# Lending more dead areas to the landed weights of a two-layer trunk, and turning the memory earlier

## The chip, the cores and the metric

The kernel runs on the 8 cores of one Trainium2 chip, every core with the same program on its own part of the tokens, and no core waits for another. The metric is the device time of the slowest core in microseconds. Engines are called by their rows' names: PE is TensorE, DVE VectorE, ACT ScalarE, POOL GpSimd, SP the queue that issues nearly all transfers.

## The reference

```python
memn = rmsnorm(mem, norm_mem)
for l in range(DEPTH):                 # DEPTH = 2, D_MODEL = 1024, 512 tokens, 256 memory tokens
    h = rmsnorm(x, norm_mix[l])
    if l % 2 == 0:                     # layer 0
        z = h @ even_w_in[e]
        q, fz, iv, g, ga, gg = jnp.split(z, EVEN_SPLITS, axis=-1)      # each 512 wide
        o_a = hgrn2_mixer(q, fz, iv, g, lb_all[e], hgrn_out_norm[e])   # 4 heads, gated recurrence
        o_b = conformer_conv(ga, gg, conv_w[e], conv_b[e], conv_ln_g[e], conv_ln_b[e])  # 31 taps
        mix = jnp.concatenate([o_a, o_b], axis=-1) @ even_w_out[e]
    else:                              # layer 1
        mix = swa_sink_attention(h, ...)
    x = x + mix
    x = x + memory_cross_attention(rmsnorm(x, norm_xattn[l]), memn, ...)
    x = x + swiglu_ffn(rmsnorm(x, norm_ffn[l]), ffn_w_in[l], ffn_w_out[l])
return rmsnorm(x, norm_final)
```

Everything is fp32. Of 512 tokens a core owns 64, but layer 0's recurrence and its keys need all tokens up to them, so `fz` and `iv` are computed for four groups of 128 tokens, the last of which (group 3, `OWN`) holds the core's own.

## The kernel before, in words

**Weights.** All weights come from memory once, as a stream of 128 units of 1 MB (4 K-tiles of 128 rows by 512 columns; a few have half). SP issues their transfers in the order of use. The names in that order are `fz`, `ga`, `gg`, `q`, `iv`, `g` (the input projection; units 0 to 13), `K00`, `K01`, `V00` (memory keys and the first half of the values, 14 to 19), `EO0`, `EO1` (output projection, 20 to 23), `XQ0*` (24 to 27), `V01` (28, 29), `XO00`, `XO01` (30 to 33), `FI0_n` (FFN in, 34 to 55), `FO0*` (56 to 67) and from 68 on the layer-1 weights. A unit lands in a slot of SBUF. Six slots are `w_raw` (0 to 5); eight pair slots serve only from unit 68 on; nine more (14 to 22, `w_extra` in the rows) are areas that another tensor needs for a while and that are lent when it is dead: KEY_SLOT 14, VALUE_SLOT 15, two ROWS_SLOTS 16 and 17, two XT_SLOTS 18 and 19, MEMORY_SLOT 20 and two ATTENDED_SLOTS 21 and 22. `plan_slots` gives every unit the slot that comes free first by a key, and the event that SP must wait for before it issues the unit's transfer. SP issues in order, so one late event holds back all that is behind it. It also waits until the unit 12 places earlier has landed.

**Layer 0's products are split.** ACT writes the upper part of each landed unit (`split_hi`, L413, to `w_hi`), DVE the rest (`split_lo`, L419, to `w_lo`), into a ring of four pairs, and PE runs three matmuls per tile, L581 to L583, or L576 to L578 for the feature-major memory keys. So a slot of a unit before 68 comes free when DVE has split it. From unit 68 on PE reads the landed weights directly (L600, L603, L618), and the slot is free when PE has used it.

**Other work** is written out by hand, each engine in its own order. DVE carries most of the vector work of layer 0: the gates, the 31 convolution taps of each of four channel tiles (`conv_taps`, L1520, 124 rows of work), `past_key` (L1533), the level scores of the recurrence (`level_product` L1554, `level_take` L1566). The memory tokens are turned by PE (`mem_turn`, L536 from mem_tok), copied by ACT with the norm's gain (`mem_hi`, to `m_hi`, L1056) and their rest is taken by DVE (`mem_lo`, L1472, to `m_lo`). `mem_turn(2)` and `(3)` reuse the PSUM banks of `(0)` and `(1)`, and wait for their `m_lo`. Later a full-precision sum of both, `m_full` (L1733), is made for the layer-1 products, after which `m_hi` and `m_lo` are dead. The row statistics of the tokens go over ACT's squares (L1079), DVE's x_ms (L1447), a GpSimd power (L1878) and DVE's x_half (L1449) to the signal x_rstd, for which ACT waits before it reads the first product of gates.

## Time and profile before

| | us |
|---|---|
| Runs | 505.41, 521.54, 573.31 (median 521.54) |
| Profiled execution, its own time | 505.02 |
| Its span (slowest core, 4) | 503.3 |
| Spans of the 8 cores | 499.3 to 503.3 |
| PE busy | 453.8 (90%) |
| DVE busy | 279.5 (56%) |
| ACT busy | 231.5 (46%) |
| Bytes moved | 140.04 MB, mean 278 GB/s |

The profiled execution agrees with the lowest of the three runs. The span runs from a core's first to its last instruction; the time is 1.7 us longer. In the forty slices of the page a slice is 12.6 us. PE is near full in nearly every slice, DVE is full from slice 1 to 12 (12 to 160 us) and nearly idle from 350 us on, and the DMA row shows three low places, at 75 to 100, 114 to 150 and 201 to 214 us, with full slices from there to the end.

### The profile page before, as it was taken

To read this page: it belongs to the slowest core of one execution; us is meant where nothing else is said; L and a number is where in the kernel's file an instruction comes from. 1 tells how busy PE (TensorE), PEld (TensorE's weight loads), DVE (VectorE), ACT (ScalarE), POOL (GpSimd) and SP (SyncE) were. 2 spreads that over 40 slices of the span, in tenths; PEclk is the share of its full clock that TensorE was granted. 3 is DMA by queue.
4 is the path that set the end of the run, shared out by engine and by line. 5 is a ranking of instruction groups with operands and counts; after the bars stand their busy time and mean duration, and the time that the engine had idled before them with its cause. 6 is when DMAs were issued, how large, how long until landed. Compare 5 with 4: busy or idle time off the path is not lost.

```text
span 503.3 us, 7686 instructions; the slowest of 8 cores (499.3 to 503.3 us)
## 1 busy us (share of the span) xinstructions
PE 453.8 (90%) x2651; PEld 342.1 (68%) x2651; DVE 279.5 (56%) x396; ACT 231.5 (46%) x318; POOL 22.2 (4%) x26
## 2 busy tenths in 40 slices
PE   0899999949999899999899999998999999999963
PEld 0787877739997678886788888644559646665632
DVE  1737999996997887398999978104110021000001
ACT  2669777364245686479777865104101011211000
POOL 0000003201301000000000000100000000000000
PEclk9999999987999999999999999999999999999999
DMA  7999991596428899389999999999999999999981
GB/s 191 313 290 332 317 327 64 90 317 202 169 85 240 268 295 337 113 245 316 336 337 335 334 281 321 338 338 333 335 342 327 337 328 339 335 332 339 333 285 35
DMA packets 21828, 140.04 MB, mean 278 GB/s; under 512 B 2464, under 2 KB 3360, under 8 KB 6048
## 3 DMA queue, kind: packets, MB, share of 16 engines
q1 hardware_dynamic: 21792, 139.57, 85.6%
q8 instruction: 22, 0.36, 0.3%
...
## 4 chain that ended last, share of the span: by engine, by line
PE 63%; DVE 13%; issue 9%; DMA 8%; ACT 4%; SPq 2%; DVEq 0%; POOLq 0%; ACTq 0%
PE gemm_ps L600 11%; PE gemm_ps L581 10%; PE gemm_ps L583 10%; PE gemm_ps L582 10%; PE gemm_ps L603 6%; DMA w_raw<-in_stream 6%; DVE w_lo L419 4%; DVE arena L1520 3%; PE gemm_ps L618 3%; PE aux_ps L536 3%; SPq L481 2%; DMA xt_raw<-in_x_feat 1%; PE aux_ps L886 1%; PE aux_ps L734 1%; PE gemm_ps L577 1%
## 5 line engine op out<-in xcount | busy, mean ns | idle before, releaser
L419 DVE TENSOR_TENSOR w_lo<-w_raw,w_hi 128x2048 fp32r<-128x2048 f32 (+1 forms) x46 | 99.0, 2169 | 13.2 <-ACT w_hi L413 13.0
L413 ACT ACTIVATE w_hi<-w_raw 128x2048 fp32r<-128x2048 f32 (+1 forms) x46 | 82.4, 1819 | 6.3 <-PE gemm_ps L583 4.3
L581 PE MATMUL gemm_ps<-w_hi,xt_hi 128*128 128x512 f32 x112 | 46.3, 413 | 15.7 <-DVE w_lo L419 15.7
L581 PE MATMUL gemm_ps<-w_hi,a_hi 128*128 128x512 f32 x136 | 55.0, 405 | 2.9 <-DVE a_lo L1619 2.0
L583 PE MATMUL gemm_ps<-w_hi,a_lo 128*128 128x512 f32 x136 | 53.2, 391 | 0.0
L582 PE MATMUL gemm_ps<-w_lo,a_hi 128*128 128x512 f32 x136 | 53.1, 390 | 0.0
L419 DVE TENSOR_TENSOR w_lo<-w_extra,w_hi 128x2048 fp32r<-128x2048 f32 (+1 forms) x22 | 49.2, 2238 | 4.8 <-ACT w_hi L413 4.0
L583 PE MATMUL gemm_ps<-w_hi,xt_lo 128*128 128x512 f32 x112 | 44.6, 398 | 0.0
L582 PE MATMUL gemm_ps<-w_lo,xt_hi 128*128 128x512 f32 x112 | 44.6, 398 | 0.0
L413 ACT ACTIVATE w_hi<-w_extra 128x2048 fp32r<-128x2048 f32 (+1 forms) x22 | 41.2, 1876 | 3.4 <-PE gemm_ps L583 3.3
L1520 DVE SCALAR_TENSOR_TENSOR arena<-arena,vec 128x128 f32<-128x128 f32 x120 | 37.3, 386 | 0.0
L600 PE MATMUL gemm_ps<-w_pairs,a_full 128*64 128x256 f32 x320 | 36.9, 382 | 0.0
L581 PEld LDWEIGHTS gemm_ps<-w_hi,xt_hi 128*128 128x128 f32 x112 | 21.7, 194 | 21.8 <-issue 17.5
L581 PEld LDWEIGHTS gemm_ps<-w_hi,a_hi 128*128 128x128 f32 x136 | 25.5, 188 | 10.8 <-issue 6.0
L1878 POOL TENSOR_TENSOR stat<-stat,minus_half 128x1 f32<-128x1 f32 (+2 forms) x11 | 11.2, 1016 | 437.5 <-DVE stat L1678 172.3
L600 PEld LDWEIGHTS gemm_ps<-w_pairs,a_full 128*64 128x64 f32 x320 | 22.3, 137 | 11.2 <-issue 0.5
L583 PEld LDWEIGHTS gemm_ps<-w_hi,a_lo 128*128 128x128 f32 x136 | 25.5, 188 | 5.6
L582 PEld LDWEIGHTS gemm_ps<-w_lo,a_hi 128*128 128x128 f32 x136 | 25.6, 188 | 4.7
L1056 ACT ACTIVATE arena<-aux_ps 128x512 f32<-128x512 f32 (+1 forms) x17 | 8.3, 507 | 41.9 <-PE aux_ps L536 32.6
L536 PEld LDWEIGHTS aux_ps<-ident,arena 128*128 128x128 f32 x103 | 12.4, 140 | 20.6 <-issue 18.6
L536 PE MATMUL aux_ps<-ident,arena 128*128 128x128 f32 x103 | 19.2, 282 | 7.6 <-DVE arena L1775 2.5
L582 PEld LDWEIGHTS gemm_ps<-w_lo,xt_hi 128*128 128x128 f32 x112 | 21.8, 194 | 4.8 <-issue 0.5
...
## 6 DMA issues: line engine op xcount, KB each, us to landing
w_raw<-in_stream SPq DMA_DIRECT2D x63, 1024.0 KB, 17.7
w_extra<-in_stream SPq DMA_DIRECT2D x33, 1024.0 KB, 15.0
w_pairs<-in_stream SPq DMA_DIRECT2D x24, 1024.0 KB, 31.1
...
arena<-in_x_tok SPq DMA_DIRECT2D x2, 1024.0 KB, 17.1
mem_tok<-in_mem SPq DMA_DIRECT2D x1, 1024.0 KB, 16.4
...
```

The source lines that it names most:

```text
L413: nc.scalar.activation(w_hi[:, pair, 0:kt], home(u)[:, 0:kt], ACT.Copy).then_inc(w_hi_ready, 1)
L419: nc.vector.tensor_tensor(w_lo[:, pair, 0:kt], home(u)[:, 0:kt], w_hi[:, pair, 0:kt].bitcast(F32), ALU.subtract).then_inc(w_lo_ready, 1)
L481: sp.dma_start(home(u)[:, 0:kt], src).then_inc(w_landed[u % LANDINGS], 16)
L536: return nc.tensor.transpose(o, i_, ident[:, :] if idn is None else idn)
L581: nc.tensor.matmul(o, hi(k), w_hi[:, slot, n], start=first, stop=False)
L582: nc.tensor.matmul(o, hi(k), w_lo[:, slot, n], start=False, stop=False)
L583: mm = nc.tensor.matmul(o, lo(k), w_hi[:, slot, n], start=False, stop=last)
L600: mm = nc.tensor.matmul(bank[CHUNK * b:CHUNK * b + CHUNK, 0:256], src(k), w[:, folded(b)], start=first, stop=last)
L603: mm = nc.tensor.matmul(bank[:, :], src(k), w, start=first, stop=last)
L618: mm = nc.tensor.matmul(bank[:, c * P + b * CHUNK:c * P + b * CHUNK + CHUNK], w[:, 2 * b + d, c * P:c * P + P], y_qt[:, t:t + CHUNK], star ...
L1520: ins = stt(conv_y[:, c], u, w, conv_y[:, c], ALU.mult, ALU.add)
L1878: tt(dst, src, minus_half[:, 0:n], ALU.pow).then_inc(s(signal), 1)
```

## The change

It changes four kinds of places, all but the first in the order of work; the amount of work stays the same.

- **Slots.** KEY_SLOT enters the plan at unit 12 (after the state's product, `state_ps`), VALUE_SLOT with the ROWS_SLOTS (after the outputs and the convolution), both only up to unit 38; the ATTENDED_SLOTS are lent from `V01` on, one after the scores and one after the attended product; MEMORY_SLOT from `XO00` on, where DVE now also makes `m_full`.
- **SP's order.** Half of the tokens, then `lb`, then `ga`'s first unit, then the other half and `ga`'s second unit; `V00`'s units ahead of the three late rows.
- **ACT and DVE, early.** Squares of two groups only ahead of the `lb` steps; x_ms and x_half behind them.
- **PE, ACT and DVE, around the memory keys.** `mem_turn(0)` and `(1)` stand inside the product of `iv`, group 3, and `mem_turn(2)` and `(3)` ahead of `g`; copies, splits, taps and level products follow. `XO01`'s splits move ahead of the attended values' rests.

```diff
-            run(name, i)
+            if (name, i) == ("iv", OWN):
+                run(name, i, (0,))
+                run(name, i, (1,))
+            else:
+                run(name, i)
...
-    free += [(CHUNKS["K00"].units[1] + 0.2, slot, ("outputs", None), LAST_LATE_ROWS) for slot in ROWS_SLOTS]
-    free += [(CHUNKS["FI0_1"].units[-1], MEMORY_SLOT, ("memory", None), len(UNITS))]
-    free += [(CHUNKS["XO00"].units[0], slot, ("attended", None), FIRST_DIRECT) for slot in ATTENDED_SLOTS]
+    free += [(CHUNKS["iv"].units[1] + 0.7, KEY_SLOT, ("state", None), LAST_LOW_ROWS)]
+    free += [(CHUNKS["K00"].units[1] + 0.2, slot, ("outputs", None), until)
+             for slot, until in zip((VALUE_SLOT, *ROWS_SLOTS), (LAST_LOW_ROWS, LAST_LATE_ROWS, LAST_LATE_ROWS))]
+    free += [(CHUNKS["V01"].units[n] + 0.2, slot, (event, None), FIRST_DIRECT)
+             for n, (slot, event) in enumerate(zip(ATTENDED_SLOTS, ("scores", "attended")))]
+    free += [(CHUNKS["XO00"].units[0] + 0.2, MEMORY_SLOT, ("memory", None), len(UNITS))]
...
+                elif kind == "state":
+                    sp.wait_ge(s("state_ps"), 1)
...
+                elif kind == "scores":
+                    sp.wait_ge(s("xs_ps"), 2)
...
-            row(lb_rows[:, 0], a["lb"], "lb_landed")
-            units("ga", "gg")
+                if half == 0:
+                    row(lb_rows[:, 0], a["lb"], "lb_landed")
+                unit(CHUNKS["ga"].units[half])
...
-            units("g", "V00")
+            units("g", "EO0")
             sp.wait_ge(s("decay_ps"), 3)
             for n, name in enumerate(("out_norm", "ln_g", "ln_b")):
                 row(late_rows[:, n], a[name], "late_rows_landed")
-            units("V00", "EO0")
...
-            gemm("iv", 3, x_group(OWN))
+            gemm("iv", OWN, x_group(OWN), units=(0,))
+            mem_turn(0)
+            mem_turn(1)
+            gemm("iv", OWN, x_group(OWN), units=(1,))
...
             level(-1)
-            mem_turn(0)
-            mem_turn(1)
-            gemm("g", 0, x_group(OWN))
             mem_turn(2)
             mem_turn(3)
+            gemm("g", 0, x_group(OWN))
...
-            for g in range(GROUPS):
-                act.wait_ge(s(f"x_tok_landed{g // 2}"), 16)
...
+            token_squares(0)
             act.wait_ge(s("lb_vector"), 1)
...
+            token_squares(1)
             act.wait_ge(s("x_rstd"), 1)
...
+            gate_input(0)
             hi_through("ga")
-            for g in range(GROUPS):
+            for g in range(1, GROUPS):
                 gate_input(g)
...
-            value(3)
             mem_hi(0)
             mem_hi(1)
+            hi_through("K00", 0)
+            value(3)
...
             hi_through("K00")
+            mem_hi(2)
+            mem_hi(3)
+            level(0)
             bank = wait_done(act, "g")
...
-            mem_hi(2)
-            mem_hi(3)
-            level(0)
             level(1)
...
-            dve.wait_ge(s("x_squared"), GROUPS)
-            ts(x_ms, x_ss, 1.0 / D, EPS, ALU.mult, ALU.add).then_inc(s("x_ms"), 1)
-            dve.wait_ge(s("x_root"), 1)
-            ts(x_half, x_rstd, 0.5, None, ALU.mult)
-            ts(q_scale, x_rstd[:, OWN:OWN + 1], P ** -0.5, None, ALU.mult).then_inc(s("x_rstd"), 1)
...
             ts(half_rest, row, 0.5, None, ALU.mult).then_inc(s("lb_vector"), 1)
+            dve.wait_ge(s("x_squared"), GROUPS)
+            ts(x_ms, x_ss, 1.0 / D, EPS, ALU.mult, ALU.add).then_inc(s("x_ms"), 1)
+            dve.wait_ge(s("x_root"), 1)
+            ts(x_half, x_rstd, 0.5, None, ALU.mult)
+            ts(q_scale, x_rstd[:, OWN:OWN + 1], P ** -0.5, None, ALU.mult).then_inc(s("x_rstd"), 1)
             lo_through("ga")
...
             past_key(2)
-            conv_taps(13, 20)
-            dve.wait_ge(s("qe_exp"), 1)
-            dve.wait_ge(s("qt_ready"), 1)
-            tt(qe_t, qe_t, q_t, ALU.mult).then_inc(s("qe_ready"), 1)
             mem_lo(0)
             mem_lo(1)
+            conv_taps(13, 15)
...
-            lo_through("K00")
+            lo_through("K00", 0)
             level_take(-1)
             mem_lo(2)
             mem_lo(3)
+            lo_through("K00")
+            level_product(0)
+            conv_taps(15, 20)
...
-                    if n == 1:
-                        tt(m_full[:, :, :], m_hi[:, :, :].bitcast(F32), m_lo[:, :, :].bitcast(F32),
-                           ALU.add).then_inc(s("m_whole"), 1)
...
-            attended_lo()
             lo_through("XO01", 0)
+            attended_lo(0)
+            attended_lo(1)
             lo_through("XO01", 1)
+            tt(m_full[:, :, :], m_hi[:, :, :].bitcast(F32), m_lo[:, :, :].bitcast(F32),
+               ALU.add).then_inc(s("m_whole"), 1)
             residual("XO0", 0)
```

How the order reads now. First DVE between the last `past_key` (L1533 before, L1552 after) and the level products (L1554 before, L1570 after). The other names are L1520 taps (now L1539), L1472 `mem_lo` (L1491), L419 `split_lo` (L426), L1562 the first `level_take` (L1578), L1543 the product for `qe` (L1593), L1574 the gate (L1596). Before:

```order
L1533 TENSOR_TENSOR arena<-arena,scratch 128x512 x2
L1520 SCALAR_TENSOR_TENSOR arena<-arena,vec 128x128 x28
L1543 TENSOR_TENSOR arena<-arena 128x512
L1472 SCALAR_TENSOR_TENSOR m_lo<-aux_ps,vec,m_hi 128x256 x4
L419 TENSOR_TENSOR w_lo<-w_raw,w_hi 128x2048 x2
L1562 TENSOR_TENSOR arena<-aux_ps,ident 128x512
L1472 SCALAR_TENSOR_TENSOR m_lo<-aux_ps,vec,m_hi 128x256 x4
L1574 SCALAR_TENSOR_TENSOR arena<-arena 128x512
L1554 TENSOR_TENSOR scratch<-scratch,arena 128x4x64 x2
L1554 TENSOR_TENSOR scratch<-scratch,arena 128x8x32 x2
L1554 TENSOR_TENSOR scratch<-scratch,arena 128x16x16 x2
L1566 COPY_PREDICATED arena<-lev_mask,aux_ps 128x512
```

And of the changed kernel:

```order
L1552 TENSOR_TENSOR arena<-arena,scratch 128x512 x2
L1491 SCALAR_TENSOR_TENSOR m_lo<-aux_ps,vec,m_hi 128x256 x4
L1539 SCALAR_TENSOR_TENSOR arena<-arena,vec 128x128 x8
L426 TENSOR_TENSOR w_lo<-w_raw,w_hi 128x2048
L1578 TENSOR_TENSOR arena<-aux_ps,ident 128x512
L1491 SCALAR_TENSOR_TENSOR m_lo<-aux_ps,vec,m_hi 128x256 x4
L426 TENSOR_TENSOR w_lo<-w_raw,w_hi 128x2048
L1570 TENSOR_TENSOR scratch<-scratch,arena 128x4x64 x2
L1539 SCALAR_TENSOR_TENSOR arena<-arena,vec 128x128 x20
L1593 TENSOR_TENSOR arena<-arena 128x512
L1596 SCALAR_TENSOR_TENSOR arena<-arena 128x512
L1570 TENSOR_TENSOR scratch<-scratch,arena 128x8x32 x2
```

The memory's rests now stand right behind `past_key`, 20 of the 28 taps went behind the second split of `K00` and the first level product.

Second, ACT ahead of the first gates: L1079 squares (now L1093), L1082 to L1087 the `lb` steps (L1098 to L1103), L413 `split_hi` (L420), L1056 from gemm_ps the gate inputs (L1068). Before:

```order
L1079 ACTIVATE arena,stat<-arena 128x1024 x4
L1082 ACTIVATE arena<-arena 128x512
L1084 ACTIVATE arena<-arena 128x512
L413 ACTIVATE w_hi<-w_raw 128x2048
L1087 ACTIVATE arena<-arena 128x512
L413 ACTIVATE w_hi<-w_raw 128x2048
L1056 ACTIVATE arena<-gemm_ps,stat 128x512 x4
L413 ACTIVATE w_hi<-w_raw 128x2048
```

And of the changed kernel:

```order
L1093 ACTIVATE arena,stat<-arena 128x1024 x2
L1098 ACTIVATE arena<-arena 128x512
L1100 ACTIVATE arena<-arena 128x512
L420 ACTIVATE w_hi<-w_raw 128x2048
L1103 ACTIVATE arena<-arena 128x512
L1093 ACTIVATE arena,stat<-arena 128x1024 x2
L1068 ACTIVATE arena<-gemm_ps,stat 128x512
L420 ACTIVATE w_hi<-w_raw 128x2048
L1068 ACTIVATE arena<-gemm_ps,stat 128x512 x3
L420 ACTIVATE w_hi<-w_raw 128x2048
```

Two of the four squares moved behind the split of `ga`'s first unit and the `lb` steps, and one gate input ahead of the split of its second.

Third, SP behind the memory tokens: L481 (now L492) is a unit, L489 (L500) the late rows, L513 (L524) the own tokens; w_extra_54 is KEY_SLOT, _56 and _57 the ROWS_SLOTS, _58 and _59 the XT_SLOTS. Before:

```order
L481 DMA w_raw<-in_stream 128x2048 x6
L489 DMA arena<-in_out_norm 128x512
L489 DMA arena<-in_ln_g 128x512
L489 DMA arena<-in_ln_b 128x512
L481 DMA w_raw<-in_stream 128x2048 x2
L513 DMA x<-in_x_tok 128x1024
L481 DMA w_extra_58<-in_stream 128x2048
L481 DMA w_extra_59<-in_stream 128x2048
L481 DMA w_raw<-in_stream 128x2048 x5
L481 DMA w_extra_56<-in_stream 128x2048
L481 DMA w_extra_57<-in_stream 128x2048
```

And of the changed kernel:

```order
L492 DMA w_raw<-in_stream 128x2048 x8
L500 DMA arena<-in_out_norm 128x512
L500 DMA arena<-in_ln_g 128x512
L500 DMA arena<-in_ln_b 128x512
L524 DMA x<-in_x_tok 128x1024
L492 DMA w_extra_58<-in_stream 128x2048
L492 DMA w_extra_59<-in_stream 128x2048
L492 DMA w_raw<-in_stream 128x2048 x2
L492 DMA w_extra_54<-in_stream 128x2048
L492 DMA w_raw<-in_stream 128x2048 x3
L492 DMA w_extra_55<-in_stream 128x2048
```

The two units of `V00` moved ahead of the three rows, and KEY_SLOT and VALUE_SLOT (w_extra_55) take unit 24 and unit 28, which `w_raw` and the rows' slots took before.

## Rows read from the trace of the kernel before

**Rows 1.** The page, parts 2 and 4: DMA share in 40 slices, shares of the chain that ended last.

```profile
DMA  7999991596428899389999999999999999999981
...
PE 63%; DVE 13%; issue 9%; DMA 8%; ACT 4%; SPq 2%; DVEq 0%; POOLq 0%; ACTq 0%
```

**Rows 2.** Each core's span and mean granted TensorE clock: cores 2 and 4.

```profile
core 2: 502.6 us, clock 0.979
...
core 4: 503.3 us, clock 0.987
```

**Rows 3.** Waits, core 2 from 470 us on: total us, times, longest us.

```profile
PE gemm_ps L600 <- DMA w_extra<-in_stream: 1.5, 2, 1.0
...
PE gemm_ps L600 <- DMA w_raw<-in_stream: 0.5, 1, 0.5
```

**Rows 4.** Waits, core 4 from 470 us on.

```profile
PE gemm_ps L600 <- DMA w_extra<-in_stream: 2.9, 3, 1.4
...
PE gemm_ps L600 <- DMA w_raw<-in_stream: 2.5, 2, 2.0
```

**Rows 5.** Busy table, core 4: stretch, its us, busy by engine, PE clock, DMA share, GB/s.

```profile
75.00:100.00 25.00, 25.00 (x117) 19.11 (x116) 24.82 (x67) 14.24 (x20) 8.19 (x4) 1.00 0.34 77
```

**Rows 6.** Timeline of SP's queue, core 2: start us, us, engine, line, operation, count.

```profile
94.64 0.88 SPq L481 DMA_DIRECT2D w_raw<-in_stream  x2
```

**Rows 7.** DMA issues of 0.4 us, cores 4 (124.2) and 2 (245.2): KB, us to landing.

```profile
w_raw<-in_stream SPq DMA_DIRECT2D x1, 1024.0 KB, 5.2
...
w_extra<-in_stream SPq DMA_DIRECT2D x1, 1024.0 KB, 12.8
```

**Rows 8.** Timeline of VectorE, core 2: as group 6, then [idle before <- releaser].

```profile
96.16 7.43 DVE L1520 SCALAR_TENSOR_TENSOR arena<-arena,vec 128x128 f32<-128x128 f32 x28
...
105.70 5.66 DVE L419 TENSOR_TENSOR w_lo<-w_raw,w_hi 128x2048 fp32r<-128x2048 f32 x2
...
120.40 0.76 DVE L1566 COPY_PREDICATED arena<-lev_mask,aux_ps 128x512 f32<-128x512 uint32 x1 [4.26 <-PE aux_ps L734]
...
121.73 2.29 DVE L419 TENSOR_TENSOR w_lo<-w_raw,w_hi 128x2048 fp32r<-128x2048 f32 x1 [0.57 <-ACT w_hi L413]
...
208.91 0.69 DVE L1704 TENSOR_TENSOR a_lo<-aux_ps,a_hi 128x512 fp32r<-128x512 f32 x1 [6.05 <-ACT a_hi L1056]
...
242.29 2.28 DVE L1733 TENSOR_TENSOR m_full<-m_hi,m_lo 128x2048 f32<-128x2048 f32 x1
```

**Rows 9.** Timeline of TensorE, core 2, columns as in group 8.

```profile
92.57 0.79 PE L581 MATMUL gemm_ps<-w_hi,xt_hi 128*128 128x512 f32 x1
...
98.47 1.05 PE L734 MATMUL aux_ps<-arena 128*128 128x128 f32 x8
...
113.67 5.46 PE L750 MATMUL aux_ps<-arena 128*128 128x128 f32 x24 [6.94 <-DVE m_lo L1472]
...
247.42 0.41 PE L536 MATMUL aux_ps<-ident,arena 128*128 128x128 f32 x2 [1.36 <-DVE arena L1727]
```

**Rows 10.** Timeline of ScalarE, core 2.

```profile
33.35 1.92 ACT L413 ACTIVATE w_hi<-w_raw 128x2048 fp32r<-128x2048 f32 x1 [1.45 <-DMA w_raw<-in_stream]
...
36.32 1.92 ACT L413 ACTIVATE w_hi<-w_raw 128x2048 fp32r<-128x2048 f32 x1 [0.53 <-DMA w_raw<-in_stream]
...
100.05 1.57 ACT L1056 ACTIVATE m_hi<-aux_ps,vec 128x256 fp32r<-128x256 f32 x4 [0.64 <-PE aux_ps L536]
```

**Rows 11.** Timeline of VectorE, core 2, early.

```profile
31.80 0.17 DVE L1449 TENSOR_SCALAR stat<-stat 128x4 f32<-128x4 f32 x1 [1.26 <-POOL stat L1878]
...
39.44 0.43 DVE L1461 TENSOR_SCALAR arena<-arena 128x512 f32<-128x512 f32 x1
```

**Rows 12.** Timeline of GpSimd, core 2.

```profile
96.44 12.77 POOL L1897 TENSOR_TENSOR scratch<-arena 128x512 f32<-128x512 f32 x3 [8.81 <-DVE arena L1533]
```

**Rows 13.** Timeline of TensorE after the pause at 347: cores 4 and 7.

```profile
349.63 3.60 PE L603 MATMUL gemm_ps<-w_raw,m_full 128*128 128x512 f32 x8
...
347.65 5.30 PE L603 MATMUL gemm_ps<-w_raw,m_full 128*128 128x512 f32 x8
```

26 lines of the change are left out of this document (15 added, 11 removed).

## The prediction

> **What bounds the kernel now.** I read four views in this order: the page with its chain of waits, the spans of the cores, the waits at the end of the run, and the timelines of the stretches that the change touches.
>
> The chain that ended last is 63% PE, 13% DVE and 8% DMA [rows 1]. So three resources take turns, and one has to ask where each of them sets the end. The slowest cores are 4 and 2, at 503.3 and 502.6 us [rows 2]. At the end, from 470 us on, PE waits for landed weights: 2.0 us on core 2 [rows 3] and 5.4 us on core 4 [rows 4]. All else at the end is PE at work. The reader is to see that the wait is small on core 2, and that core 2 is behind for another reason: its granted clock is 0.979 against 0.987. Without the waits core 4 would end at 497.9 and core 2 at 500.6 us. More prefetch can therefore give core 4 5.4 us, and the slowest core only 503.3 - 500.6 = 2.7 us.
>
> Why does PE wait for weights at the end, when transfers of 140 MB need less than the span? The DMA row has three holes, at about 75 to 100, 114 to 150 and 201 to 214 us, and is full from there on [rows 1]. In the first hole the share is 0.34 at 77 GB/s [rows 5]. In the holes there was no free slot; from 226 us on the stream is the limit, and what was lost in the holes is paid at the end.
>
> Between 50 and 150 us DVE is the limit. On core 2 it is idle there for 4.26 us and 0.57 us close together, at 116 to 122 us [rows 8], because the first level scores came late: PE had stood 6.94 us for the second half of `m_lo` [rows 9], which on DVE stood behind 28 taps (7.43 us), and behind both splits of `K00` (5.66 us) [rows 8].
>
> **The change part by part, on core 2.**
>
> *Slots.* More areas are lent earlier, so the holes are partly filled. Unit 53 is the place to look, since from there on old and new plan own the same number of slots. Before, it is issued at about 245.2 us and lands 12.8 us later, at 258.0 [rows 7], in a full queue, behind the wait for `m_full`, which ends at 242.29 + 2.28 = 244.6 [rows 8]. After, unit 53 waits only for a split that ends about 243.8 us (estimate: one split before the 244.49 that follows `m_full`), and the queue should be empty then. A transfer issued into an empty queue landed in 5.2 us [rows 7]. So it lands at about 249.2, some 9 us earlier. PE itself will come earlier too, by the 2.8 us summed below, so 6.2 us of lead are left against a need of 5.4 us on core 4 and 2.0 on core 2. The end waits go: -2.0 on core 2, -5.4 on core 4. Bounds: nothing is gained (the queue is as full as before) to all of it. I take all, as the lead is larger than the need, and keep 0 for the range. The added waits (`state_ps`, `xs_ps`) hold all of SP's queue behind them, but ask for events that lie before the units' old times, so I cost them at nothing.
>
> *Memory turned earlier.* `m_lo(0)` and `(1)` now stand right behind the last `past_key`, which ends at 96.16 us, where the taps begin [rows 8]. The last `iv` product takes PE from 92.6 to 98.5 us [rows 9], so its first half ends about 95.5. Four transposes follow, a quarter to a half of a microsecond, then ACT's copies, 1.57 for four, 0.39 each [rows 10]. The first `m_lo` can start at about 96.7, the second 0.4 later; both would have started at 96.16. That is a **new wait** of 1.0 us on DVE with taps, `K00` splits and level products queued behind it; the nearest bounds are 0.4 and 1.5. PE no longer stands for `m_lo(1)`, since that one waits for one split and two taps in place of 28 taps and two splits, and the level scores come before DVE asks. So of 4.26 + 0.57 = 4.8 us the 1.0 is given back: **-3.8**. The least is 0 (a new pause of PE ahead of the second level takes its place), the most 4.8. The moved taps add no work. GpSimd's subtractions begin at the same event as before.
>
> *Early part.* This one speaks against the change. ACT's chain of gates starts on core 2 with the split of `ga`'s second unit at 36.32 and runs without a pause from there to the operand that DVE's gate work waits for, so what it starts later, DVE ends later. It now needs x_rstd first, and x_ms stands behind the `lb` steps. These end today at 39.44 + 0.43 = 39.87 [rows 11]. They follow `ga`'s first unit, which waited for its landing at 33.35; one landing per 36.32 - 33.35 = 3.0 us [rows 10], and one unit less ahead of it gives 36.9. Then x_ms, GpSimd and x_half: 1.26 of waiting and some 0.4 of DVE [rows 11], so about 38.6. The chain starts 38.6 - 36.3 = **+2.3** us later. Bounds: 0, if the gate input and split that stand in either order fill the wait, and 2.4, all of it with the second half of the tokens landing late. I take 2.3.
>
> *`m_full` moved.* At 242.29 it sat ahead of a split, and PE then stood 1.36 us for a residual behind [rows 9]. In its new place DVE has been idle for 6.05 us before the attended rest [rows 8], into which the split of `XO01` moves; so its 2.28 us are hidden. **-1.3**; bounds -1.4 and +1.0, if the cover is missing and the next residual is late by part of it.
>
> *`V00` ahead of the late rows, `XO01`'s splits.* The pair of units is issued at 94.64 [rows 6] behind those rows and the memory keys' products come ahead of it on PE; no wait of PE there names a transfer, so nothing is on the path. 0.
>
> **Sum.** -3.8 + 2.3 - 1.3 = -2.8, and -2.0 at the end: core 2 goes from 502.6 to 497.8 us. Core 4 goes to 503.3 - 5.4 - 2.8 = 495.1. Core 2 is then the slowest. The profiled execution took 505.02 for a span of 503.3, so 1.7 are added: **499.5 us**, 1.1% less. The median of the three runs, 521.5, lies far above this execution; the lowest, 505.4, agrees with it, and the sum is made against that.
>
> **A rule weighed against a row.** GpSimd's three subtractions begin at 96.44 and take 12.77 us on core 2 [rows 12], beside 28 taps in 7.43 (0.265 each) and then two splits in 5.66 [rows 8]. The Trainium skill, page "SBUF — State Buffer", section "SBUF: two separate sides", says that DVE and GpSimd share one pair of ports as an exclusive lock, and that a DVE operation with two SBUF inputs and a GpSimd one block each other for a whole instruction. By that rule `m_lo`, which reads PSUM, and DVE's new wait of 1.0 us would let GpSimd finish earlier, and the splits behind would be free of it. The result would be some 1 us better than the sum.
>
> **The rivals.**
>
> 1. *Forecast, 0.60*: end waits go, core 2 keeps a modest gain; 499.5.
> 2. *Free of GpSimd, 0.10.* Two splits that took 5.66 take 4.6 (twice the 2.29 of a lone one) as GpSimd has been done sooner, 1.1 us more: 498.4. For it: the 5.66 beside the 2.29 [rows 8]. Against: GpSimd starts at the same event.
> 3. *More than forecast, 0.15.* The early part costs nothing (2.3), there is no new wait (1.0), and the splits gain 1.1: 499.5 - 4.4 = 495.1, and 494 with the bounds of `m_full`. Against it: DVE's x_ms lies behind a chain that I can count.
> 4. *The stream stays the limit, 0.10.* If the areas are lent too late to fill the holes, or SP's in-order waits eat the lead, core 4 keeps its 5.4: 503.3 - 0 (the gain before is swallowed by waiting for weights) + 1.7 = 505; half of it 502.5. Against it: the holes are wide and the events early.
> 5. *Slower than before, 0.05.* PE pauses in new places: ahead of the second level, inside `K00` and ahead of the turning of the convolution. After one and the same pause, at about 347 us, eight matmuls took 3.60 us on core 4 and 5.30 on core 7 [rows 13], 1.7 us for the lower granted clock. If two such pauses replace the old one (+3.4), the 3.8 are lost and the early part costs 2.3, then core 2 is at 502.6 - 2.0 - 1.3 + 3.4 + 2.3 = 505.0, time 506.7. It decides as soon as DVE's saving is under 505.0 - 503.3 = 1.7 us. The 24 matmuls that took 5.46 after the 6.94 us pause [rows 9] speak against it: the old pause has its price already, and it goes.
>
> **Range and chances.** The range reaches to 493 (case 3 with a little more) and 507 (case 5): 493 to 507. A change of more than 2%, 10 us, is what a measurement of this kernel can tell. Faster by more needs less than 494.9, two thirds of case 3 and a share of the unknown: 0.17. Slower by more needs 515, which no case reaches: 0.04 for what I do not see. Within 2%: 0.79.
>
> **What the profile will show.** The DMA row is fuller in the three holes, and the wait for weights from 470 us on is gone on core 4. DVE's idle of 4.26 at about 116 to 120 us on core 2 is gone, and one of about 1.0 stands at 96. ACT's split of `ga`'s second unit starts near 38.6 + 0.6. `m_full` stands at about 215 us, and the pause of 1.36 at 247 is gone. The granted clock orders the cores at the end: core 2 or 0 last. The prediction is wrong if DVE's pause has only moved behind the next level, or if the waits for weights stay.

## The result and the profile after

The changed kernel took 499.42 us in the median of four runs; three of them lie between 498.92 and 499.46, and a fifth took 498.79. The kernel before took 504.25 in a further run. Against the kernel before the ratio is **0.9887, interval 0.9863 to 0.9911**. That is 1.1% less, inside the 2% that count here as no change. The profiled execution took 499.46 us, with a slowest core of 497.8 us.

In some runs of nearly every kernel the cores of one die show a low granted clock (521.5 and 573.3 us before, 522.2 after); these are left out of the ratio and of the times below, and as the kernel before ran at a low clock on nearly all its cores in every run on the chips of the experiments, the experiments are compared with the changed kernel.

The page, parts 2 and 4, as in [rows 1], with the GB/s of the same forty slices:

```profile
DMA  7999992849629999899799999999999996999991
...
GB/s 207 277 325 344 325 294 86 218 115 303 233 86 286 306 305 282 232 319 290 219 300 332 336 277 350 336 334 344 338 336 342 334 330 229 286 332 338 329 337 62
...
PE 70%; DVE 11%; issue 8%; ACT 5%; DMA 4%; SPq 1%; DVEq 0%; POOL 0%; ACTq 0%; POOLq 0%
```

Three of the cores, as in [rows 2]:

```profile
core 2: 492.6 us, clock 0.984
...
core 4: 497.7 us, clock 0.978
...
core 5: 497.8 us, clock 0.974
```

The holes in the DMA row are partly filled: slices 6 and 7 have 2 and 8 in place of 1 and 5, slices 10 and 11 have 6 and 2 in place of 4 and 2, slice 16 has 8 in place of 3 (counted from 0). Slice 8 has become emptier, 4 in place of 9, so part of the first hole has only moved. A new low place stands in slice 33 (411 to 423 us, 229 GB/s). The chain has 70% PE in place of 63%, and 4% DMA in place of 8%. No core but one (0.8 us on core 1) waits for weights from 300 us on; [rows 3] and [rows 4] have no row that answers to them on cores 2 and 4. The last cores are now 5 and 4 (clock 0.974 and 0.978), and core 2 is one of the first.

The table of busy time on core 4, columns as in [rows 5]:

```profile
75.00:100.00 25.00, 25.00 (x118) 19.03 (x117) 23.28 (x63) 15.39 (x23) 6.38 (x3) 1.00 0.49 150
...
340.00:360.00 20.00, 16.83 (x93) 8.50 (x93) 5.46 (x16) 6.51 (x23) 0.00 (x0) 0.91 1.00 340
...
402.00:445.00 43.00, 41.26 (x277) 25.35 (x277) 4.77 (x12) 5.70 (x16) 0.54 (x1) 0.92 0.95 308
```

The first stretch moved 150 GB/s in place of 77. The other two show a granted clock of 0.91 and 0.92, where the same core had 1.00 in the kernel before. The first is the place of [rows 13].

Unit 53's issue, columns as in [rows 7], from core 4 at 242.4 us:

```profile
w_raw<-in_stream SPq DMA_DIRECT2D x1, 1024.0 KB, 5.9
```

5.9 us in place of 12.8: the queue was empty, and the unit landed at 248.3 us.

ScalarE on core 4, `ga`'s two splits, answering to [rows 10]:

```profile
30.12 1.92 ACT L420 ACTIVATE w_hi<-w_raw 128x2048 fp32r<-128x2048 f32 x1 [0.80 <-DMA w_raw<-in_stream]
...
38.94 1.90 ACT L420 ACTIVATE w_hi<-w_raw 128x2048 fp32r<-128x2048 f32 x1
```

VectorE on core 4 in the stage of the memory keys, and `m_full`, answering to [rows 8]:

```profile
99.37 1.66 DVE L1491 SCALAR_TENSOR_TENSOR m_lo<-aux_ps,vec,m_hi 128x256 fp32r<-128x256 f32 x4 [1.14 <-ACT m_hi L1068]
...
100.94 2.59 DVE L1539 SCALAR_TENSOR_TENSOR arena<-arena,vec 128x128 f32<-128x128 f32 x8
...
107.82 2.28 DVE L426 TENSOR_TENSOR w_lo<-w_raw,w_hi 128x2048 fp32r<-128x2048 f32 x1
...
110.69 5.33 DVE L1539 SCALAR_TENSOR_TENSOR arena<-arena,vec 128x128 f32<-128x128 f32 x20
...
211.72 2.29 DVE L1869 TENSOR_TENSOR m_full<-m_hi,m_lo 128x2048 f32<-128x2048 f32 x1
```

GpSimd there, answering to [rows 12]:

```profile
98.43 3.11 POOL L1917 TENSOR_TENSOR scratch<-arena 128x512 f32<-128x512 f32 x3 [8.80 <-DVE arena L1552]
...
112.47 7.06 POOL L1917 TENSOR_TENSOR scratch<-arena 128x512 f32<-128x512 f32 x1 [10.92 <-PE aux_ps L748]
```

TensorE on core 4, answering to [rows 9] and [rows 13]:

```profile
118.34 2.05 PE L748 MATMUL aux_ps<-scratch 128*128 128x128 f32 x8 [3.15 <-DVE scratch L1570]
...
345.02 0.63 PE L547 MATMUL aux_ps<-ident,arena 128*128 128x128 f32 x4 [2.33 <-DVE arena L1792]
...
345.48 5.30 PE L614 MATMUL gemm_ps<-w_raw,m_full 128*128 128x512 f32 x8
...
411.77 4.93 PE L927 MATMUL aux_ps<-arena,mem_v 128*128 128x64 f32 x32 [1.05 <-DVE mem_v L1650]
...
416.63 7.51 PE L611 MATMUL gemm_ps<-w_raw,a_full 128*64 128x256 f32 x48
```

The 28 taps now take 2.59 + 5.33 us, a split 2.28, the first rest waits 1.14 us for ACT, and `m_full` is at 211.72 us. GpSimd's three subtractions start in that wait and take 3.11 us; a later one of the same size, beside the twenty taps, takes 7.06. PE's long pause is 3.15 us, for the level scores, in place of one of 5.94 on this core and 6.94 on core 2, for `m_lo`. The granted clock stood at its lower level in and behind that pause for 6.8 to 10.2 us on all eight cores of the kernel before, 8.5 in the mean, and now for 0 to 6.8, 3.4 in the mean. At the end stand two slow places: eight matmuls in 5.30 us, and 48 in 7.51 us, which at full clock take 3.60 ([rows 13]) and 5.40 (shown below).

### Where the time went, stage by stage

Starts of splits mark the stages on every core. Each figure is a mean over the eight cores of the profiled execution, worked out from the starts of the named rows of `split_hi` and `split_lo` (the n-th is unit n's):

| us | before | after |
|---|---|---|
| start to split_hi of unit 5 | 35.3 | 37.8 |
| to split_lo of 12 | 46.6 | 45.7 |
| 12 to 16 (memory keys) | 38.8 | 34.5 |
| 16 to 28 | 65.8 | 65.7 |
| 28 to 53 | 85.3 | 83.9 |
| 53 to the end | 229.2 | 227.9 |
| of it PE waiting for weights | 2.3 | 0.1 |
| lead: from unit 53's landing to its split | 15.2 | 21.2 |

So the early part costs 2.5 - 0.8 = 1.7 us, the memory keys' stage gives 4.3, `m_full` and `XO01` 1.4. The end gives only 1.3, though 2.2 us of waiting went. The sum is 5.4 us in the mean of the cores, and the slowest core went from 503.3 to 497.8.

### The profile page after: what moved, and what is told of

Its sections match the earlier page's. It is cut to its first block, busy times and chain, and to the rows that moved or that the text cites. A ratio compares the mean times of both kernels' runs of the same rounds, so it can differ in the third digit from the quotient of the medians.

```text
span 497.8 us, 7682 instructions; the slowest of 8 cores (490.4 to 497.8 us)
## 1 busy us (share of the span) xinstructions
PE 457.8 (92%) x2651; PEld 345.8 (69%) x2651; DVE 278.1 (56%) x396; ACT 231.5 (47%) x318; POOL 28.9 (6%) x26
## 4 chain that ended last, share of the span: by engine, by line
PE 70%; DVE 11%; issue 8%; ACT 5%; DMA 4%; SPq 1%; DVEq 0%; POOL 0%; ACTq 0%; POOLq 0%
PE gemm_ps L611 18%; PE gemm_ps L592 10%; PE gemm_ps L594 9%; PE gemm_ps L593 9%; PE gemm_ps L614 7%; DMA w_raw<-in_stream 4%; DVE w_lo L426 4%; PE aux_ps L547 3%; PE gemm_ps L629 3%; ACT w_hi L420 2%; PE aux_ps L898 1%; DVE arena L1539 1%; PE aux_ps L748 1%; PE aux_ps L927 1%; PE gemm_ps L588 1%
## 5 line engine op out<-in xcount | busy, mean ns | idle before, releaser
L426 DVE TENSOR_TENSOR w_lo<-w_raw,w_hi 128x2048 fp32r<-128x2048 f32 (+1 forms) x44 | 95.0, 2172 | 15.9 <-ACT w_hi L420 14.9
L420 ACT ACTIVATE w_hi<-w_raw 128x2048 fp32r<-128x2048 f32 (+1 forms) x44 | 79.1, 1816 | 5.1 <-PE gemm_ps L594 4.6
L592 PE MATMUL gemm_ps<-w_hi,xt_hi 128*128 128x512 f32 x112 | 46.6, 416 | 17.7 <-DVE w_lo L426 14.0
L426 DVE TENSOR_TENSOR w_lo<-w_extra,w_hi 128x2048 fp32r<-128x2048 f32 (+1 forms) x24 | 53.7, 2242 | 7.0 <-ACT w_hi L420 7.0
L420 ACT ACTIVATE w_hi<-w_extra 128x2048 fp32r<-128x2048 f32 (+1 forms) x24 | 45.1, 1878 | 3.2 <-PE gemm_ps L594 3.1
L1539 DVE SCALAR_TENSOR_TENSOR arena<-arena,vec 128x128 f32<-128x128 f32 x120 | 35.3, 367 | 0.0
L614 PE MATMUL gemm_ps<-w_raw,m_full 128*128 128x512 f32 x64 | 30.8, 628 | 0.0
L547 PEld LDWEIGHTS aux_ps<-ident,arena 128*128 128x128 f32 x103 | 12.5, 140 | 18.8 <-issue 16.7
L594 PEld LDWEIGHTS gemm_ps<-w_hi,xt_lo 128*128 128x128 f32 x112 | 21.7, 194 | 4.8
```

The costliest lines, as they stand in the source:

```text
L420: nc.scalar.activation(w_hi[:, pair, 0:kt], home(u)[:, 0:kt], ACT.Copy).then_inc(w_hi_ready, 1)
L426: nc.vector.tensor_tensor(w_lo[:, pair, 0:kt], home(u)[:, 0:kt], w_hi[:, pair, 0:kt].bitcast(F32), ALU.subtract).then_inc(w_lo_ready, 1)
L547: return nc.tensor.transpose(o, i_, ident[:, :] if idn is None else idn)
L592: nc.tensor.matmul(o, hi(k), w_hi[:, slot, n], start=first, stop=False)
L594: mm = nc.tensor.matmul(o, lo(k), w_hi[:, slot, n], start=False, stop=last)
L614: mm = nc.tensor.matmul(bank[:, :], src(k), w, start=first, stop=last)
```

## Experiments

The kernels of a group ran on the same chip: the first four, the next four, and the last four. The chip of the result above is not on record with them, so where a time is set beside the changed kernel's 499.1 us (the mean of its four runs from 498.79 to 499.46), chips are compared too; on the last of the three the changed kernel itself took 498.6.

**The early part undone.**

```diff
-                if half == 0:
-                    row(lb_rows[:, 0], a["lb"], "lb_landed")
-                unit(CHUNKS["ga"].units[half])
+            row(lb_rows[:, 0], a["lb"], "lb_landed")
+            units("ga", "gg")
...
             token_squares(0)
+            token_squares(1)
...
+            (x_ms, x_half and q_scale back ahead of the lb steps)
```

`gate_input(0)` also goes back behind both splits of `ga`.

> The changed kernel with its early part undone: all tokens, then lb, then both units of ga; four squares ahead of the lb steps; x_ms and x_half ahead of the lb steps. Theory (the early part costs): in the changed kernel ACT's split of ga's second unit starts 8.8 us after that of the first on every core, because of the chain split, lb steps, x_ms, GpSimd, x_half; with it undone the split starts about 2.1 us earlier, as soon as the unit has landed (35.5 against 38 us), and everything behind is earlier by that: 497.4 us, ratio to the kernel before 0.984 to 0.985. Rival (the landings decide): DVE is waited for elsewhere between 45 and 80 us and takes the 2 us up again; 499.4 us, ratio 0.988 to 0.989.

Measured: the runs that count took 495.91, 496.39, 496.65 and 496.89 us, mean 496.5, against 498.8 to 499.5 of the changed kernel and 497.9 to 499.7 in its later runs. ScalarE on core 4:

```profile
31.40 1.92 ACT L420 ACTIVATE w_hi<-w_raw 128x2048 fp32r<-128x2048 f32 x1 [1.70 <-DMA w_raw<-in_stream]
...
34.24 1.92 ACT L420 ACTIVATE w_hi<-w_raw 128x2048 fp32r<-128x2048 f32 x1 [0.41 <-DMA w_raw<-in_stream]
```

The second split starts 2.8 us behind the first and waits for nothing but its unit (0.41 us), where it was 8.8 us behind. On all cores of the changed kernel the distance was 8.80 to 8.82 us, which is a chain and no landing. The mean of `split_lo` of unit 12 is at 81.5 in place of 83.6 us, and the following stages are unchanged (34.53, 65.7, 83.9). The kernels of this chip that keep the early part have it at 82.7 to 83.0 us. The theory holds, and the price of the early part on the path is 1.2 to 2.0 us.

**The old plan of slots.**

```diff
-    free += [(CHUNKS["iv"].units[1] + 0.7, KEY_SLOT, ("state", None), LAST_LOW_ROWS)]
...
-    free += [(CHUNKS["XO00"].units[0] + 0.2, MEMORY_SLOT, ("memory", None), len(UNITS))]
+    (the four lines of the kernel before)
```

> The changed kernel with the old plan of slots (KEY_SLOT and VALUE_SLOT unused, ATTENDED_SLOTS and MEMORY_SLOT lent as late as before), all else kept. Theory (the plan buys the lead, and the cores without a low clock had been bound by landing): the waits for weights from 470 us on come back, 5 to 9 us on cores at full clock and 2 to 4 us on those with two low stretches, since PE comes earlier by 3 us; slowest core 500 to 503, time 502 to 504, ratio 0.995 to 1.000. Rival (the earlier m_full and splits alone free the slots in time): waits under 1 us, 499.4 us, ratio 0.989.

Measured: 498.29, 498.75, 498.77 us. The rival was right in its number; its reason, the earlier `m_full`, falls in a run below. The waits of the eight cores from 440 us on hold one row for weights, on core 2 at clock 0.988:

```profile
PE gemm_ps L608 <- DMA w_raw<-in_stream: 0.4, 1, 0.4
```

The lead at unit 53 fell from 21.2 to 17.2 us, so the plan does put units in earlier. But the last unit lands as early against the split of unit 53 (216.9 us behind it) as in the run without the early part (217.6) and in the changed kernel (217.9 and, on another chip, 215.0). From unit 105 on SP waits for a slot and the queue runs empty; this is the low place in slice 33. On core 4 of the changed kernel unit 107 is issued at 420.4 us and lands 6.1 us later; in the kernel before, on the same core, it was issued at 420.0 and took 15.3 us, in a queue that was still full. Once the queue is empty there, more lead brings nothing: of the 6 us gained at unit 53 the last unit kept some 2, against the split of 53 (217.9 us behind it, 219.8 before).

**The old order around the memory keys**, on PE, ACT and DVE.

```diff
-            gemm("iv", OWN, x_group(OWN), units=(0,))
-            mem_turn(0)
-            mem_turn(1)
-            gemm("iv", OWN, x_group(OWN), units=(1,))
+            gemm("iv", 3, x_group(OWN))
...
-            mem_lo(0)
-            mem_lo(1)
-            conv_taps(13, 15)
+            conv_taps(13, 20)
...
-            lo_through("K00", 0)
+            lo_through("K00")
             level_take(-1)
```

> The changed kernel with the order around the memory keys undone on PE, ACT and DVE (memory turned behind the iv product, 28 taps ahead of the memory's rests, both splits of K00 together). Theory (the order gives DVE 4 to 5 us): the split of K01's first unit starts 4.6 us later, the pause of 4.3 us before the first predicated copy is back; end 504 us, ratio 0.997 to 1.000, unless the weights' lead is then larger, which changes nothing without waits. Rival (the gain is paid back later, in the pauses of PE at 118 and 131 us): 501 us or less, ratio 0.992.

Measured: 519 to 533 us in seven runs, which neither the theory nor the rival had, since the granted clock was low on most cores in all of them. The distance from `split_lo` of 12 to that of 16 was 38.0 to 40.2 us on the eight cores of the profiled execution, mean 38.9, as in the kernel before (38.8), against 34.5. The stage's part of the theory holds; its price at a normal clock is left to a run below, which makes this change alone.

What the order did to the clock is the larger effect on this chip. The page's row of the granted clock in tenths, of this run (core 7, slices of 13.2 us) and then of the changed kernel (core 5, 12.4 us):

```profile
PEclk9999999968888788888888999999999988888887
...
PEclk9998999997999999999999999999999997999998
```

On six of eight cores the granted clock is 0.81, between the two levels, from 122 to 126 us on until 286 us, 4 to 8 us behind the stretch at the lower level that goes with the old pause for `m_lo` (5.94 to 6.94 us). The stages from 16 to 28 and from 28 to 53 take 71.8 to 73.1 and 94.6 to 94.9 us on these cores, where the other two took 65.7 and 83.7: 17 to 18 us together. Two of the six have it a second time, from 444 us on. The mean clock of a core was under 0.94 in 48 of the 56 cores' records of this kernel, and in 204 of 232 of the kernel before on the three chips (29 runs); of all kernels with the new order on these chips it was in 24 of 472 (59 runs). The order around the memory keys is all that sets this run apart from the changed kernel, so the order decides it there. Which part of the order does, and why the profiled execution of the kernel before had the same pause and no 0.81 behind it, is open.

**One piece of V10 ahead of the turned probabilities.**

```diff
                 direct("V10", 1, mem_rows(1), units=(0,), fold=False)
+                direct("V10", 0, mem_rows(0), units=(1,), fold=False)
                 for j in range(PAIRS):
...
-                        if j < PAIRS - 1:
-                            direct("V10", 0, mem_rows(0), units=(1,), fold=False)
```

> The changed kernel with one piece of layer 1 moved on PE: the second half of the memory values' first product stands ahead of the turning of the probabilities, in place of between its halves, so it fills PE's pause of 2.33 us at about 343 us. Theory (the granted clock falls after that pause, and this costs 1.7 us in the eight matmuls behind): pause at 343 gone, one of about 1.3 us in place of the 0.84 at 351, and the eight matmuls take 3.6 us on every core; 499.4 - 1.8 - 1.7 = 496 us, ratio 0.981 to 0.983. Rival (the low clock comes on some cores whatever PE did before): only the pause is saved, 1.8 us, the low stretch stands elsewhere; 497.6 us, ratio 0.985. Third: V10's product comes late for its copy and nothing is saved, 0.989.

Measured: 494.44, 494.63, 495.19 and 495.65 us, mean 495.0, **4.1 us less** than the changed kernel's mean of 499.1, and 3.6 less than the run with the old plan on the same chip (498.6). TensorE on core 4:

```profile
337.39 7.13 PE L614 MATMUL gemm_ps<-w_raw,m_full 128*128 128x512 f32 x16
...
345.41 0.63 PE L547 MATMUL aux_ps<-ident,arena 128*128 128x128 f32 x4 [0.45 <-DVE arena L1791]
```

Its row of the busy table, columns as in [rows 5]:

```profile
340.00:360.00 20.00, 18.02 (x126) 9.83 (x125) 5.25 (x15) 5.99 (x26) 0.00 (x0) 1.00 1.01 337
```

Sixteen matmuls run in 7.13 us without a pause, which is full clock, a pause of 0.45 us is left, and the granted clock of 340 to 360 us is 1.00 on all eight cores; in the changed kernel it was 0.91 on six of eight. The stage from 53 to the end takes 223.6 us, against 227.9 in the changed kernel and 227.7 and 227.0 in the first two kernels of this chip. The theory was right that the low clock follows the pause, and even a little low: 1.9 us of the pause are saved and the rest is clock. Between 402 and 445 us three of eight cores still had 0.92, where seven had it in the changed kernel. It costs them about 3 us: the stage takes 225.0 to 225.3 us on them and 221.7 to 222.5 on the four at full clock without a long wait for weights. The fifth waited 2.2 us for them.

**Three parts of the end undone together**: the old plan, `m_full` at its old place, `XO01`'s splits at theirs.

```diff
+                    if n == 1:
+                        tt(m_full[:, :, :], ...).then_inc(s("m_whole"), 1)
...
             attended_lo(0)
             attended_lo(1)
+            lo_through("XO01", 0)
             lo_through("XO01", 1)
```

> The changed kernel with three parts undone together: the old plan of slots, m_full back at the second FFN product, XO01's splits back behind the attended rests. The run with the old plan alone kept the end free of waits, so something else gives the lead. Lead is here the time from unit 53's landing to its split: 15.2 us before, 17.2 with the old plan alone, 21.3 in the changed kernel. Theory (the early m_full opened the queue): the lead is 15 us again, unit 52 is issued only behind m_full, and waits for weights of 2 to 5 us stand at the end of the cores at full clock; slowest core 498 to 500, time 500 to 501.5. Rival (turning the memory earlier and V00 ahead of the rows gave it): lead 17 us, no waits; time 499.8 (the 1.3 us of m_full's place alone).

Measured: 499.18 to 499.84 us, lead 16.4 us, and 0.2 us of waits on one core. The stage from 28 to 53 took 85.5 in place of 83.9 us, so these moves save 1.6 us there. My theory on the queue behind `m_full` fell for this plan: with everything of the end undone no wait of more than 0.2 us came back. The rival's number, 499.8, was right. The whole is only 0.4 to 0.9 us slower (mean 499.5 against 499.1 and 498.6), less than 1.6, since the stage behind varies with the clock.

**`m_full` alone put back, the new plan kept.**

```diff
+                    if n == 1:
+                        tt(m_full[:, :, :], ...).then_inc(s("m_whole"), 1)
...
-            tt(m_full[:, :, :], ...).then_inc(s("m_whole"), 1)
             residual("XO0", 0)
```

> The changed kernel with m_full alone put back at the second FFN product, the new plan of slots kept, in which unit 47 waits for it. Theory (a late event blocks all behind it in SP's order): unit 47 is issued at about 243 us in place of 213, the queue runs empty from 225 to 243 us, PE waits for weights soon after and at the end; 505 us or more. Rival (the other slots' lead is enough to live through 30 us without an issue): 500.8 us, the 1.3 us that m_full costs in DVE's order and nothing else.

Measured: 509.62 to 512.47 us. The page's GB/s row:

```profile
GB/s 207 267 341 344 335 280 48 259 104 306 170 159 339 307 276 227 325 18 0 268 323 339 351 337 256 353 342 339 342 350 344 342 329 347 323 346 348 345 320 30
```

The waits of core 3 for landed weights, columns as in [rows 3]:

```profile
ACT w_hi L420 <- DMA w_extra<-in_stream: 8.8, 8, 2.8
...
ACT w_hi L420 <- DMA w_raw<-in_stream: 7.9, 9, 2.2
...
PE gemm_ps L611 <- DMA w_extra<-in_stream: 3.3, 1, 3.3
```

Slices 17 and 18 (217 to 242 us) moved 18 and 0 GB/s. The unit that waits for `m_full` stops all behind it, the lead falls to 3.2 us, ACT waits 8.8 + 7.9 us for landings, and PE 3.3 us for one unit later. In the new plan the place of `m_full` is no free choice.

**Four taps in the new wait.**

```diff
             past_key(2)
+            conv_taps(13, 14)
             mem_lo(0)
             mem_lo(1)
-            conv_taps(13, 15)
+            conv_taps(14, 15)
```

> The changed kernel with four of the eight taps moved from behind the memory's first rests to ahead of them, into the new wait of 1.14 us. Theory (that wait is idle time of the engine that is the bound): four taps of 0.267 us fit, the first rest starts at its old time, the split of K01's first unit is 1.1 us earlier; 498.3 us. Rival (the shared ports): in the wait GpSimd's three subtractions run undisturbed in 3.1 us; with taps beside them either the taps grow to 0.35 us each or GpSimd takes 6 us and more, the later taps and the split grow from 2.59 and 2.28, and 0.3 to 0.8 us of the 1.1 are lost; 498.6 to 499.4 us.

Measured: 496.89 and 497.77 us, both below what theory and rival had. The stage of the memory keys took 33.98 us on seven cores in place of 34.53, half of the 1.14, and 34.50 on the eighth. VectorE and GpSimd on core 4:

```profile
97.56 1.13 DVE L1539 SCALAR_TENSOR_TENSOR arena<-arena,vec 128x128 f32<-128x128 f32 x4
...
98.79 1.66 DVE L1491 SCALAR_TENSOR_TENSOR m_lo<-aux_ps,vec,m_hi 128x256 fp32r<-128x256 f32 x4
...
100.36 2.03 DVE L1539 SCALAR_TENSOR_TENSOR arena<-arena,vec 128x128 f32<-128x128 f32 x4
...
97.85 3.87 POOL L1918 TENSOR_TENSOR scratch<-arena 128x512 f32<-128x512 f32 x3 [8.80 <-DVE arena L1552]
```

The four taps fit in the wait (1.13 us, 0.28 each, though GpSimd started 0.3 us behind them) and the rest does not wait. But the next four take 2.03 us, where eight took 2.59, and GpSimd's three subtractions 3.87 in place of 3.11. So taps and subtractions slow each other down, by turns, and half of the wait had been GpSimd's time alone. The kernel before had both outcomes: 28 taps in 7.43 us beside GpSimd's three subtractions in 12.77 on core 2 ([rows 8], [rows 12]) and five others, and on cores 3 and 4 the reverse. Core 4:

```profile
95.68 9.86 DVE L1520 SCALAR_TENSOR_TENSOR arena<-arena,vec 128x128 f32<-128x128 f32 x28
...
95.96 3.38 POOL L1897 TENSOR_TENSOR scratch<-arena 128x512 f32<-128x512 f32 x3 [8.80 <-DVE arena L1533]
```

That is 0.35 us a tap in place of 0.27. The Trainium skill, page "SBUF — State Buffer", section "SBUF: two separate sides", says that a VectorE operation with two SBUF inputs and a GpSimd operation that reads SBUF take the shared pair of ports by turns, whoever starts first for its whole instruction. The run agrees in that one side's gain is the other's loss. What the fall of the time holds beyond 0.55 us is within the spread of the clocks (stage from 53 on: 226.9 against 227.9).

**Early part undone, V10 moved, four taps in the wait**: the three diffs shown above, together.

> The changed kernel with the early part undone, V10's piece ahead of the turning of the probabilities, and the four taps in the wait. The first two saved 2.6 and 4.3 us by their lowest and middle times; if they add up, 492.5 us, and 491.8 with the taps. Rival: PE now comes earlier by some 7 us than in the changed kernel at the end, cores at full clock then wait for weights again (2.2 us on one core of the V10 run), since the stream has its own end; 493.5 us.

Measured: 490.48, 491.20 and 491.35 us, mean **491.0**. That is 8.1 us, 1.6%, under the changed kernel, and 14.0 us, 2.8%, under the profiled execution of the kernel before (each on another chip). Theory and rival, 491.8 and 493.5, were both a little high. The waits of core 0 from 440 us on:

```profile
PE gemm_ps L610 <- DMA w_raw<-in_stream: 1.7, 2, 1.1
```

TensorE on core 4 at the second slow place:

```profile
401.78 3.76 PE L926 MATMUL aux_ps<-arena,mem_v 128*128 128x64 f32 x32 [1.05 <-DVE mem_v L1648]
...
405.47 5.40 PE L610 MATMUL gemm_ps<-w_raw,a_full 128*64 128x256 f32 x48
```

Eight cores have a clock of 0.988 to 0.997. The 48 matmuls that took 7.51 us take 5.40, and the 32 before them 3.76 in place of 4.93; 3.3 us are the price of the second low stretch, which this run has on one core. The rival showed on core 0 alone, with 1.7 us of waits; two more cores have 0.4.

**The order around the memory keys alone, all else as before**: the lines of the diff of the old order above with their signs turned round, in the kernel before.

> The kernel before with the order around the memory keys alone (PE, ACT and DVE); slots, SP's order, the early part, m_full and XO01 as before. Theory (K00's and K01's stage gives 4.3 us, from the split of unit 12 to that of unit 16: 38.8 to 34.5 us): split of unit 53 at about 267.6 us; all earlier splits also bring the issues forward, so lead 15 to 16 us; end 229.2 - up to 2.3 us behind; slowest core 498.3, time 497.5 to 500. Against it: if the end is set by the stream, waits of 3 to 5 us are there at full-clock cores and the time is 500 to 501.

Measured: 496.71 to 498.31 us, mean 497.5. The stage takes 34.53 us, the lead is 16.3, and one core has waits for weights:

```profile
PE gemm_ps L608 <- DMA w_extra<-in_stream: 1.1, 1, 1.1
...
PE gemm_ps L608 <- DMA w_raw<-in_stream: 0.5, 1, 0.5
```

This one part takes 7.6 us off the 505.0, where the whole change took off 5.9. On the same chip the changed kernel's mean was 498.6, 1.1 us more, but the runs of the two overlap (496.7 to 498.3 and 497.9 to 499.7), so no more is shown than that the rest of the change brought nothing. By stages it costs 2.0 us up to unit 12 (83.1 against 81.1) and gives 1.6 between 28 and 53. The waits at the end are all but gone without a new plan, without an early `m_full`, without `V00`'s move. The kernel before took 516.5 us or more in each of its eleven runs on this chip, at the low clock told of above, and this kernel had it in none of its five: there the one part is worth 19 us.

**`V00` back behind the late rows.**

```diff
-            units("g", "EO0")
+            units("g", "V00")
             sp.wait_ge(s("decay_ps"), 3)
...
+            units("V00", "EO0")
```

> The changed kernel with V00's units back behind the three late rows. Theory: nothing waits for those units, the time is that of the changed kernel on the same chip within 0.3 us, unit 19 lands at 108 in place of 97 us. Rival (it frees the queue for EO0 and XQ0): unit 28 is issued later and the lead at unit 53 falls by 1 us or more, with waits at the end.

Measured: 498.03, 498.22 and 499.74 us. On the same chip the changed kernel took 497.86, 498.17, 498.61 and 499.73. Lead 21.7 against 21.2 us. This part costs and brings nothing.

**The changed kernel again**, without an edit.

> The changed kernel itself, to stand on the same chip as the others. If the stream's rate differs from chip to chip, the 74 MB from unit 53 to the last take less than the 239 us of its first profile (others took 232 to 236); time 498.5 to 499.5, whatever the rate, as no wait stood at its end.

Measured: those four, mean 498.6. Against the kernel before on this chip the ratio is 0.9646, interval 0.9628 to 0.9663, in place of 0.9887; the difference is the kernel before, with its low clock on this chip.

From unit 53's landing to that of the last 236.2 us passed, where its first profile had 239.1; the kernels with the end undone and with the keys' order alone had 232.6 and 233.1, and the kernel before 235.0. From unit 67's landing to that of 90, where the queue is never empty, the first profiles took 79.3 (before) and 80.1 us (after), and the others 77.6 to 79.3, with 76 to 82 on single cores. The first two lie at the upper end of that; that the link was slower in them is likely, and not shown.

The stage from 53 to the end, without any wait for weights, shows what a low clock costs: 223.6 and 223.7 us on the two cores with neither low stretch, 225.1 and 225.3 on the two with the one at 343 us, 226.9 on the three with the one at 411 us, and 228.6 on the one with both. In the changed kernel's first profile six of eight cores had the first and seven the second, here three and four; the mean of the stage was 227.9 and is 225.9.

**The fastest kernel with the old plan of slots**: the diff of the old plan above, in that kernel.

> The kernel with the early part undone, V10's piece moved and the four taps in the wait (491.0 us), and now with the old plan of slots. Theory (the plan's lead of 4 us at unit 53 cannot be kept, since from unit 105 on SP waits for a slot and not for the link): the last landing is the same against the split of unit 53, 491 us within 0.5. Rival (PE is 8 us earlier now and needs each microsecond of lead): waits for weights of 2 to 3 us on most cores, 493 us.

Measured: 492.45 to 494.29 us, mean 493.2, against 491.0 with the new plan on another chip. The lead is 17.0 in place of 21.5 us, and five of eight cores wait for weights; core 4, at clock 0.992:

```profile
PE gemm_ps L607 <- DMA w_extra<-in_stream: 3.4, 3, 2.0
...
PE gemm_ps L607 <- DMA w_raw<-in_stream: 0.6, 1, 0.6
```

Now the rival was right: PE is 8 us earlier, and the lead is needed. On core 4 the queue is not empty at unit 107, which took 14.0 us from issue to landing. The mean wait is 1.7 against 0.3 us.

## Why the prediction was right or wrong

The time came out (499.5 us forecast, 499.4 measured), and the 497.8 of the slowest core too, but that second agreement is luck. The 497.8 were worked out for core 2, which came at 492.6, and were measured on core 5, for which nothing was forecast; core 4 was forecast at 495.1 and came at 497.7. Core 2 fell by 10.0 us in place of 4.8: 0.9 in the early part, where +2.3 was forecast, 4.6 in the memory keys' stage (3.8), 0.4 behind it (0), 1.4 up to unit 53 (1.3) and 2.7 at the end (2.0). What came out is nearer to the sum in the mean of the cores, 5.4 us. Two of the steps failed, one baseline misleads, and others were off in size.

- **What the change is measured from.** The forecast is a fall of 1.1% from the profiled execution, and 0.9887 was measured. Set beside the median shown, 521.5, the same 499.5 reads as a fall of 4.2%, and that did not happen: with the lowest, 505.4, a later run, 504.3, and the profiled execution agreeing, the median was not what this kernel takes at a normal clock. The prediction said so in a sentence, and gave no second figure for the ratio. A forecast of a change has to name the one baseline it is a change from.
- **Slots: the failed step.** Its arithmetic held: unit 53 landed 10.0 us earlier in the mean (9 forecast), into an empty queue, the lead grew by 6.0 (6.2 forecast), the waits at the end went. But on the three other chips the slots were not what took them away. With the old plan they were gone too, down to 0.0 to 0.2 us in the mean of the cores, in the three kernels of about this speed (the old plan alone, the end undone, the keys' order alone). What failed is "the end waits go", derived from the lead at unit 53. The step took a lead at 250 us as a lead at 490 us. Two facts stood between: SP runs out of slots at unit 105, so that lead beyond some 2 us is lost; and the stream and PE were so near to balance in the kernel before that 1.1 us more of lead, which the earlier splits bring by themselves, and perhaps a slightly faster link were enough. What took the waits away in the changed kernel's first profile isn't settled, since the kernel before gave no usable profile on the other chips. Only in the fastest kernel, 8 us earlier, did the plan show a worth of its own, 1.7 against 0.3 us of waits.
- **Each core keeps its granted clock: a step that was not written down and failed.** Core 4 was forecast at 495.1 and came at 497.7. It had full clock from 340 us on before, and now two low stretches, [rows 13]'s and one at 412 us. Its stage from 53 to the end should have fallen by its 5.4 us of waits and fell by 1.7. In the kernel before, the three cores without a low stretch behind 300 us (1, 3, 4) waited 4.4 to 5.4 us for weights and the other five 0 to 2.0, so both kinds ended at nearly the same time. When the waits went, cores at full clock gained and the others set the end. That is why core 4 moved by 5.6 us and not by 8.2: the clock took the place of the waits. The second profile of the changed kernel gives the prices, 1.6 us for the first stretch, 3.2 for the second and 4.9 for both, and the run with V10's piece moved takes 3.6 to 4.1 us off by one pause.
- **Memory turned earlier: too small.** 3.8 us were forecast on core 2, and 4.6 measured; the mean of the cores is 4.3. The new wait was 1.14 (1.0 forecast). What I put in a rival of its own, being free of GpSimd, is part of it: taps and both splits took 7.43 + 5.66 = 13.1 us on core 2 and now 2.58 + 5.33 + 4.55 = 12.5. The splits gave the 1.1 that the rival had priced, and the taps took 0.5 of it back, so its weight of 0.10 was too low and its price too high by half. The granted clock is at its lower level for 5.1 us less in the mean around the old pause, as rival 5 had noted that the old pause has its price already; how much of the 4.3 us that is, no run shows.
- **What the old order does to the clock on other chips: in no term and no rival.** Rival 5 has the low clock as a cost of new pauses. On the three other chips the kernel before took 516.5 us or more in every run, the changed kernel with the old order lost 17 to 18 us to it in its profile, and the kernels with the new order did not; on the last of these chips the change is worth 3.5%.
- **Early part: right in the mean, not on its core.** 2.3 us were forecast for core 2; 1.7 came between the two first profiles in the mean, and 1.2 to 2.0 by undoing it. On core 2 itself the split of `ga`'s second unit started at 35.4 us and not at 39.2, as the first unit landed early there, 26.6 us being the start of its split, and the chain of 8.80 us behind it began so much sooner.
- **`m_full`: right.** 1.3 forecast, 1.4 measured, 1.6 by undoing it together with `XO01`; the pause of 1.36 us at 247 is gone. What the text did not see is that the new plan hangs on it: 12 us are lost where it is put back alone.
- **`V00`: right**, 0 forecast and measured.

Of the signs named ahead, the pause of 4.26 us is gone, the new one of 1.1 us is there, `m_full` is at 212 us (215 forecast). ACT's split is at 38.9 us on core 4, where 39.2 was forecast for core 2, which has 35.4. "Core 2 or 0 last" was wrong: which core is last is a matter of the clock in that run.
